# First up-projection unit computed in thirds of its columns, two of them before and between the sample tokens' output product and statistics

**Profiler page.** The page is one execution under the profiler, slowest core; times in us unless marked ns, Lnnn a source line. Parts: engine busy times, 40 slices in busy tenths (PEclk is TensorE's granted clock), DMA queues, the critical chain, the costliest instruction groups (busy, mean ns, idle before and its releaser), DMA issues.

```text
span 2261.6 us, 37213 instructions; the slowest of 8 cores (2248.9 to 2261.6 us)
## 1 busy us (share of the span) xinstructions
PE 2170.0 (96%) x15758; PEld 1418.7 (63%) x15758; DVE 952.2 (42%) x1065; ACT 329.7 (15%) x488; POOL 149.2 (7%) x284
## 2 busy tenths in 40 slices
PE   4999999999999999999999899999999999999994
PEld 2656666666666666655665566776677667766783
DVE  1272423232222221125436423762377227722676
ACT  2530100100110112211112411001100110011110
POOL 0000000000000010122222000000000000000000
PEclk8999999999999999999999999999999999999997
DMA  8645455544445496489999133443344434433444
GB/s 203 147 87 96 80 99 93 97 83 91 87 82 101 82 194 148 84 138 168 165 157 154 31 74 69 81 76 60 72 75 75 75 65 75 80 64 73 75 75 168
DMA packets 51281, 226.18 MB, mean 100 GB/s; under 512 B 6192, under 2 KB 8624, under 8 KB 32304
## 3 DMA queue, kind: packets, MB, share of 16 engines
q0 software_dynamic: 40320, 189.06, 48.4%
q1 hardware_dynamic: 10800, 34.75, 4.7%
HBM read 400.63 MB, written 12.20 MB: 183 GB/s over the span
## 4 chain that ended last, share of the span: by engine, by line
PE 92%; DMA 3%; DVE 2%; issue 1%; ACT 1%; DVEq 0%; SPq 0%; ACTq 0%; POOLq 0%
PE PS L609 63%; PE PS L956 19%; DMA Z<-xT 2%; PE PS L641 2%; PE PS L724 1%; PE PS L712 1%; PE PS L762 1%; PE PS L873 1%; DVE BIG L1553 1%; DMA UW<-cv 1%; PE PS L785 1%; PE PS L847 0%; PE PS L799 0%; PE PS L837 0%; ACT UW L995 0%
## 5 line engine op out<-in xcount | busy, mean ns | idle before, releaser
L609 PE MATMUL PS<-BIG,wbuf 128*128 128x384 bf16 (+1 forms) x3840 | 634.9, 327 | 1.2 <-ACT UW L1084 1.2
L609 PE MATMUL PS<-Z,wbuf 128*128 128x384 bf16 x3648 | 599.0, 327 | 0.0
L609 PEld LDWEIGHTS PS<-BIG,wbuf 128*128 128x128 bf16 x3840 | 375.6, 98 | 253.4 <-issue 2.6
L609 PEld LDWEIGHTS PS<-Z,wbuf 128*128 128x128 bf16 x3648 | 355.7, 98 | 234.2 <-issue 2.3
L956 PE MATMUL PS<-M,wbuf 128*128 128x288 bf16 x2048 | 261.5, 286 | 0.1
L609 PE MATMUL PS<-M,wbuf 128*128 128x384 bf16 x1344 | 228.5, 326 | 4.1 <-DVE BIG L1386 1.9
L956 PEld LDWEIGHTS PS<-M,wbuf 128*128 128x128 bf16 x2048 | 200.3, 98 | 51.1 <-issue 0.3
L1467 DVE SCALAR_TENSOR_TENSOR UW<-PS,rbc 128x1152 f32<-128x1152 f32 x64 | 86.9, 1357 | 325.1 <-PE PS L609 316.0
L956 PE MATMUL PS<-UW,wbuf 128*128 128x288 bf16 x1536 | 199.7, 286 | 0.0
L1133 ACT ACTIVATE M<-UW 128x1152 bf16<-128x1152 f32 x64 | 74.5, 1164 | 748.8 <-DVE UW L1467 748.8
L609 PEld LDWEIGHTS PS<-M,wbuf 128*128 128x128 bf16 x1344 | 127.3, 97 | 85.3 <-issue 6.0
(11 more groups left out here) (192 smaller groups left out, 1307.5 us busy)
## 6 DMA issues: line engine op xcount, KB each, us to landing
wbuf<-w_up POOLq DMA_DIRECT2D x32, 1024.0 KB, 8.1
wbuf<-w_down POOLq DMA_DIRECT2D x32, 1024.0 KB, 8.0
Z<-xT SPq DMA_DIRECT2D x16, 577.0 KB, 10.6
BIG<-xT SPq DMA_DIRECT2D x16, 576.0 KB, 7.8
y<-BIG SPq DMA_DIRECT2D x16, 576.0 KB, 5.7
wbuf<-w_cx POOLq DMA_DIRECT2D x8, 1024.0 KB, 9.6
wbuf<-w_v POOLq DMA_DIRECT2D x8, 1024.0 KB, 12.2
wbuf<-w_bu POOLq DMA_DIRECT2D x8, 1024.0 KB, 10.5
```

The costliest lines, as they stand in the source:

```text
L609: m = e.matmul(a[:, t, 0:w], lhsT=wb[:, k0 + k, col:col + P], rhs=src[:, k0 + k, t * NW:t * NW + w], start=(k == 0), stop=(k == nk - 1))
```

**Starting point.**

| | before |
|---|---|
| time, median of 3 | 2261.46 us (2261.24 to 2263.36) |
| profiled execution, its own time | 2263.43 us |
| span of the slowest core (6) in it | 2261.6 us |
| spans of the 8 cores | 2248.9 to 2261.6 us |
| TensorE matmul busy | 2170.0 us (96%) |
| VectorE / ScalarE busy | 952.2 us (42%) / 329.7 us (15%) |
| chain that ended last | PE 92%, DMA 3%, DVE 2%, ACT 1%, issue 1% |
| granted TensorE clock, mean of a core | 0.985 to 0.989 |

**Computes.**

```python
def layer(...):
    ...
    h = x + merged @ w_mix_out
    h = h + cross_attn(rmsnorm(h, norm_x_g), k_mem, v_mem, w_q, w_x_out)      # last product: o @ w_x_out
    h = h + jnp.square(jax.nn.relu(rmsnorm(h, norm_mlp_g) @ w_up)) @ w_down   # 2048 -> 8192 -> 2048
    return h, v, conv_state
```

**Change tried.** The unit `up(0,0)` is cut into thirds of its columns. The first (`upa 0`, prompt tokens 0 to 383) is put ahead of `xs 0`, the second (`upa 1`, tokens 384 to 767) between the last two `st` units and `sts`, and the last (256 prompt tokens and the 128 sample tokens) stays at the unit's old place. `upa 0` waits for the prompt columns of `X2`, the last third for the sample columns. `xs 1` now writes into the third bank of the set that `up(0,0)` holds, instead of taking a set of its own, so every later unit takes the other set than before, and two pairs of banks of the down product change places.

```diff
--- before.py
+++ after.py
@@ -101,8 +101,8 @@
         if k >= 1:
             o.append(("vv", 3, k - 1))
     o.append(("vv", 3, 15))
-    o += [("xs", 0), ("xs", 1), ("st", 2, 14), ("st", 2, 15), ("sts", 2), ("up", 0, 0), ("rb", 2, 0), ("rb", 2, 1),
-          ("rb", 2, 2), ("up", 0, 1)]
+    o += [("upa", 0), ("xs", 0), ("xs", 1), ("st", 2, 14), ("st", 2, 15), ("upa", 1), ("sts", 2), ("up", 0, 0),
+          ("rb", 2, 0), ("rb", 2, 1), ("rb", 2, 2), ("up", 0, 1)]
     o += [("up", 0, j) for j in range(2, KC)]
     for fg in range(4):
         if fg:
@@ -295,9 +295,11 @@
             o.append((u, "dve" if u[2] % 2 else "act", ("pvc", u[1], u[2])))
         elif n == "xo" or n == "xp":
             o.append((u, "dve", u))
-        elif n == "xs":
-            o.append((u, "dve", ("xsa", u[1])))
-        elif n == "up":
+        elif u == ("upa", 0):
+
+            o.append((("xs", 0), "dve", ("xsa", 0)))
+            o.append((("up", 0, 0), "dve", ("ur", 0, 0)))
+        elif n == "up" and u != ("up", 0, 0):
             o.append((u, "dve", ("ur", u[1], u[2])))
     return o
 
@@ -464,7 +466,7 @@
         PS = pst("PS", [P, 8, 512])
         acc = [PS[:, 0:3, :], PS[:, 3:6, :]]
         mb = [PS[:, 6, :], PS[:, 7, :]]
-        pair = {n: PS[:, b:b + 2, 0:TQ] for n, b in (("b", 4), ("c", 2), ("a", 0), ("d", 6))}
+        pair = {n: PS[:, b:b + 2, 0:TQ] for n, b in (("b", 0), ("c", 2), ("a", 4), ("d", 6))}
         st3 = PS[:, 7, 300:309]
         vbank = [acc[0][:, 0, :], acc[0][:, 1, :], acc[0][:, 2, :], acc[1][:, 0, :], acc[1][:, 1, :], acc[1][:, 2, :],
                  mb[0][:, :]]
@@ -874,13 +876,15 @@
                                          rhs=O[:, c, hf * 512:(hf + 1) * 512], start=(c == 0), stop=(c == 3))
                     m.then_inc(pe_unit, 1)
                 elif kind == "xs":
-                    a = take_set(u)
                     if u[1] == 0:
+                        a = take_set(u)
                         e.wait_ge(act_op, ACT["osc", 3])
+                    else:
+                        a = acc_of(("up", 0, 0))
                     for k in (range(12) if u[1] == 0 else range(12, KC)):
                         wb = slab(("xo", 3, k // 8), 4)
                         for c in range(4):
-                            m = e.matmul(a[:, (k % 12) // 4, (k % 4) * P:(k % 4 + 1) * P],
+                            m = e.matmul(a[:, k // 4 if u[1] == 0 else 2, (k % 4) * P:(k % 4 + 1) * P],
                                          lhsT=wb[:, c, (k % 8) * P:(k % 8 + 1) * P], rhs=O[:, c, NPR:TO],
                                          start=(c == 0), stop=(c == 3))
                     m.then_inc(pe_unit, 1)
@@ -889,6 +893,24 @@
                     for k in range(KC):
                         m = e.matmul(mb[0][:, 8:9], lhsT=sqsm[:, k, :], rhs=ones_b[:, 0:1], start=False,
                                      stop=(k == KC - 1), skip_group_check=True)
+                    m.then_inc(pe_unit, 1)
+                elif kind == "upa":
+                    t = u[1]
+                    if t == 0:
+                        a = take_set(("up", 0, 0))
+                        e.wait_ge(act_op, ACT["xn", 2, 15])
+                        e.wait_ge(dve_op, DVE["xn", 2, 14])
+                    wb = slab(("up", 0, 0))
+                    for k in range(KC):
+                        m = e.matmul(acc_of(("up", 0, 0))[:, t, 0:NW], lhsT=wb[:, k, 0:P],
+                                     rhs=X2[:, k, t * NW:(t + 1) * NW], start=(k == 0), stop=(k == KC - 1))
+                    m.then_inc(pe_unit, 1)
+                elif u == ("up", 0, 0):
+                    e.wait_ge(dve_op, DVE["xns",])
+                    wb = slab(u)
+                    for k in range(KC):
+                        m = e.matmul(acc_of(u)[:, 2, 0:NW], lhsT=wb[:, k, 0:P], rhs=X2[:, k, 2 * NW:TO],
+                                     start=(k == 0), stop=(k == KC - 1))
                     m.then_inc(pe_unit, 1)
                 elif kind == "up":
                     fg, j = u[1], u[2]
@@ -896,9 +918,6 @@
                     if fg and j < 2:
                         e.wait_ge(dve_op, DVE["d3" if j == 0 else "d7", fg - 1, 7])
                     wb = slab(("up", fg, j // 2))
-                    if (fg, j) == (0, 0):
-                        e.wait_ge(act_op, ACT["xn", 2, 15])
-                        e.wait_ge(dve_op, DVE["xns",])
                     linear(a, wb, (j % 2) * P, X2).then_inc(pe_unit, 1)
                 elif kind == "dm":
                     fg, m, i = u[1], u[2], u[3]
@@ -1448,7 +1467,7 @@
                 elif kind == "xsa":
                     ks = slice(0, 12) if u[1] == 0 else slice(12, KC)
                     n = 12 if u[1] == 0 else 4
-                    src = acc_of(("xs", u[1]))[:, :, :].rearrange("p a t -> p (a t)")[:, 0:n * P]
+                    src = acc_of(("xs", 0)).rearrange("p a t -> p (a t)") if u[1] == 0 else acc_of(("up", 0, 0))[:, 2, :]
                     e.wait_ge(pe_unit, PE["xs", u[1]])
                     e.tensor_tensor(out=R[:, ks, NPR:TO], in0=src.rearrange("p (k t) -> p k t", k=n),
                                     in1=R[:, ks, NPR:TO], op=ALU.add).then_inc(dve_op, 1)
```

**Outcome.** The kernel needs nearly the same time, 0.22% less.

The kernel with the change takes 2256.55 us, against 2261.7 us for the kernel before (medians of 17 executions each). The ratio is 0.9978, with a 95% interval of 0.9971 to 0.9985, that is 5.0 us less, with an interval of 3.4 to 6.6 us.

What follows compares the result with a forecast made beforehand. TensorE was taken to bound the kernel. The terms -0.65 - 2.6 - 1.7 + 1.0 summed to about -3.9 us, all on the path, giving 2257.7 us, between 2255.3 and 2261.0.

Steps and rivals of the forecast that it cites:

- idle time filled: Pause before the sample statistics: the second third takes 2.6 us of it, leaving about 0.8 us, too short for a clock fall.
- the clock: Up unit behind the sample statistics: its 48 matmuls took 9.64 us instead of 7.9; those 1.7 us come back.
- The step that failed: Ahead of the sample output product: the first third starts about 0.65 us before that product had; the pause stays 3.1 us.
- The half-clock stretch behind that pause: Behind the first pause, ahead of the sample output product: it stays, now over the first third.
- The new wait: Before the broadcast products: only 2.6 us of matmuls cover the diagonal matrix, so they wait about 1.0 us.
- The strongest way to the other side: Some 15 us of TensorE work stays at half clock: about +9 us, time about 2270 us; slower by over 0.2%: 0.07.

**Why the prediction was right, and where its terms were off.**

The main cause of the 5.0 us by which the kernel became faster is the second third of the up unit's columns, placed between the last prompt statistics and the sample statistics. With that third alone moved, the kernel was 4.7 us faster (ratio 0.9979, 0.9969 to 0.9989); with the first third alone moved it was as fast as before (ratio 0.9997, 0.9985 to 1.0008).

The gain has two parts of similar size. One is idle time filled: TensorE's pause ahead of the sample statistics went from 3.34 to 0.72 us, which is the 2.6 us of the 16 matmuls put there, as was forecast. The other is the clock. Before, the granted clock stood at 0.50 (1.2 GHz) in the microseconds behind that pause; behind the short one it stayed at 1.00 (2.4 GHz). That was forecast at 1.7 us, from the unit's 9.64 us on one core. It took 9.64 us on four cores and 10.27 to 10.55 us on the other four, so the term was somewhat small. With that third computed early, thrown away and computed again, so that no work left its place, the unit's 48 matmuls took 7.96 us on every core in place of 10.02 us in the mean: 2.1 us. That kernel was 2.7 us faster (ratio 0.9988, 0.9977 to 0.9998) with 16 matmuls more. The Trainium skill, "TensorE: Matmul & The Clock Gate", section "What's actually happening", says that the array clock has two levels, the low one being the idle state, and that activity releases it. The windows of the changed stretch agree: they show 0.50 and 1.00, with mixed values only where the clock changes within a window, and it rose again while matmuls ran.

The step that failed is the first third, put ahead of the sample tokens' output product. The prediction had it start 0.65 us before the product had started. The pause ahead of it fell only from 3.71 to 3.35 us, 0.36 us. The operation that the profile names as its releaser, ScalarE's write of the last prompt block of `X2`, ended at 1264.20 us on core 1 and the matmuls began at 1264.56 us: 0.36 us for the handover, for which the forecast start (1268.46 us, with the write ending at 1268.38 us) left 0.08 us. The third doesn't fill the pause, since its own input comes just before the pause would end anyway. The half-clock stretch behind that pause stayed, as forecast: it cost 1.6 us in the sample product before (5.36 against 3.74 us on most cores) and 1.7 us in the first third after (4.44 against 2.76 us on most cores). The prediction priced the two half-clock stretches of the kernel before at 3.7 us together, in its case for a slower kernel, and no row that it named gives the product's share; on the core that it read they cost 1.6 and 1.7 us, 3.3 us.

The new wait was right: the broadcast products wait 0.90 us for the diagonal matrix, forecast at 1.0 us. It did not exist before, when 48 matmuls followed the statistics. With 16 matmuls left behind the statistics, 2.76 us, the chain of square root, reciprocal and diagonal matrix is in sight: from 1276.83 to 1280.31 us on core 1, of which ScalarE's table load is 1.28 us. The Trainium skill, "ScalarE: Activation LUTs", section "What ACT_TABLE_LOAD costs", states 1283 ns for the load itself; the trace agrees. With only the second third moved, 32 matmuls were left there, 5.36 us, and there was no wait; the stretch of the change, from the last prompt output product to the second up unit, was 23.59 us against 24.06 us with both moved. So once the second third is moved, moving the first too costs more in the stretch (0.90 us) than it brings (0.36 us); the times, with ratios of 0.9979 and 0.9978, can't tell the two kernels apart.

The forecast sum, 0.65, 2.6 and 1.7 us gained less 1.0 us for the new wait, about 3.9 us, fits the stretch: 27.84 to 24.06 us in the mean of the cores, 3.8 us, of which idle time is 7.05 less 4.97 (on the slowest cores), or 2.1 us, and the rest the clock. It fits partly by luck, since the first third's term was 0.3 us too large and the clock's term, in the mean of the cores, 0.4 us too small. The time fell by 5.0 us, with an interval of 3.4 to 6.6 us that holds the 3.8 us. The other 1.2 us has no proven cause. Behind the stretch nothing shortened (971.1 us before, 972.2 us after), and with the PSUM sets changed alone the ratio was 0.9996 (0.9986 to 1.0006). A part may be that the stretch varies where the clock falls: it took a mean of 27.84 us in the profiled execution of the kernel before and 28.54 us in that of the kernel with the PSUM sets alone changed, up to 29.41 us on one core, while in the profiled execution of the change it never passed 25.16 us. And the profiled execution of the kernel before was a short one: the mean span of its 8 cores was 2254.9 us, where the 24 executions of it that the experiments' ratios rest on had means of 2255.6 to 2263.1 us. That the stretch was short in it too is argued, not shown. It is not only the slowest core that gained: with the second third alone moved, the mean over the 8 cores was 2252.6 us, against 2257.2 us before (medians of 10 and 24 executions), 4.6 us less.

The strongest way to the other side, a clock that stays at half over the whole stretch because there are three short pauses in place of two, did not happen on any core: the longest stretch with the change was 25.16 us, and the clock fell once at most in it.

**What to carry to other kernels.**

A pause of TensorE on the critical path can cost more than its idle time: here a pause of 3.34 us cost 2.1 us more in the slow matmuls behind it, and one of 0.72 us cost nothing more. Look at the granted clock behind the pause before pricing it. Put independent matmuls whose inputs are long ready into the pause: matmuls whose input arrives just before the pause ends fill nothing. And count what they had covered at their old place, here a scalar chain of 3.5 us behind the statistics: leave there as much work as that chain is long.

**What the runs showed of the hardware that was not expected.**

The same pause isn't always followed by the same slow stretch. With the change, the clock fell in the pause of 3.35 us (cores 0 and 5) or soon after it (five cores), and the first third took 4.43 to 5.28 us there; on core 7 the clock did not fall at all. The timeline and a window of core 7 in the kernel after:

```profile
1263.88 2.76 PE L905 MATMUL PS<-Z,wbuf 128*128 128x384 bf16 x16 [3.35 <-ACT Z L1019]
1266.47 3.74 PE L887 MATMUL PS<-M,wbuf 128*128 128x128 bf16 x64
```

```profile
1264.00:1266.00 2.00, 2.00 (x14) 1.18 (x13) 0.00 (x0) 0.00 (x0) 0.00 (x0) 1.00 0.00 0
```

Its stretch took 22.35 us, 1.7 us less than the 24.03 us of five others. In the changed stretch, pauses of 0.46 to 0.90 us were followed by no fall on any core of the three kernels that had them: the change, the second third moved alone, and the second third computed twice.
